# Output gates of a hybrid decoder step: full-precision products replaced by three products of rounded halves

### What does this kernel compute?

```python
def rmsnorm(y, g):            # y * rsqrt(mean(y*y) + 1e-6) * g
    return grouped_rmsnorm(y, g, 1)
...
    x = x + hier_moe(rmsnorm(x, lw['g_ffn']), ...)
    e = rmsnorm(p.astype(x.dtype) @ lw['w_ple_proj'], lw['g_ple'])
    x = x + jax.nn.sigmoid(rmsnorm(x, lw['g_ple_gate']) @ lw['w_ple_gate']) * e
...
y_prompt = rmsnorm(xp, g_final)
y_sample = rmsnorm(xs, g_final)
```

### What was edited?

GpSimd, idle in this stage before, makes each gate's weights into a rounded high half (a copy to fp32r) and a low half (weights minus high half, rounded). The halves lie in other pairs of the weight ring: the high half in the pair four places on, the low half over the weights themselves. ScalarE makes the high half of each input block (`hTR`) with the gain, before it squares the block; VectorE makes the low half (`hT_lo`) in one operation in place of the multiplication that made `hT`. A gate is then 24 single-pass products: high by high, high by low and low by high. TensorE waits for GpSimd's low half of the block instead of for the weights' landing. The tensors `wb`, `wb2`, `wb3a` and `wb3` get a second name of type fp32r at the same place.

```diff
+        def gate_block(j, part):
+            m = j // 2 + (4 if part == "hi" else 0)
+            home = ((wb, wbR), (wb2, wb2R), (wb3a, wb3aR))[0 if m < 3 else 1 if m < NPR else 2][part != "w"]
+            pair = home[:, 2 * m:2 * m + 2] if m < 3 else home[:, (2 * m - 4) % 6:(2 * m - 4) % 6 + 2] if m < NPR else home[:, m - NPR]
+            return pair.rearrange("p u a b -> p (u a b)").rearrange("p (k c) -> p k c", k=KC)[:, :, (j % 2) * P:(j % 2 + 1) * P]
+        hT_lo = wb3R[:].rearrange("p m u a b -> p (m u a b)")[:, 0:KC * T].rearrange("p (k t) -> p k t", k=KC)
...
# GpSimd, behind its last work
+            for j in range(8):
+                if j % 2 == 0:
+                    pool.wait_ge(w_land[j // 2], n_loops * (8 * LS) + 16)
+                    pool.wait_ge(w_free.sem, w_free.at(n_loops, (-5, -4, -3, -3)[j // 2]))
+                    pool.sem_inc(gate_room, 1)
+                    pool.wait_ge(gate_room, j // 2 + 1)
+                eng.tensor_copy(gate_block(j, "hi"), gate_block(j, "w")).then_inc(gate_hi, 1)
+                pool.wait_ge(gate_hi, j + 1)
+                eng.tensor_tensor(gate_block(j, "lo"), gate_block(j, "w"), gate_block(j, "hi").bitcast(F32), ALU.subtract).then_inc(gate_lo, 1)
...
# ScalarE
             for j in X3:
                 act.wait_ge(dve_end.sem, dve_end.at(f"x3_{j}"))
+                act_f(hTR[:, j, :], xT[:, j, :], ACT.Identity, scale=par[:, C_GPG + j:C_GPG + j + 1]).then_inc(act_end.sem, 1)
                 ch.step(act_f(sq[:, j, :], xT[:, j, :], ACT.Square, scale=1.0 / 32), act_end, f"sg{j}")
...
# VectorE
+            def low_input(p):
+                for j in (p, p + 4):
+                    dve.wait_ge(act_end.sem, act_end.at(f"hg{j}"))
+                    if j == 0:
+                        dve.wait_ge(w_free.sem, w_free.at(n_loops, -2))
+                    v.scalar_tensor_tensor(out=hT_lo[:, j, :], in0=xT[:, j, :], scalar=par[:, C_GPG + j:C_GPG + j + 1],
+                                           in1=hTR[:, j, :].bitcast(F32), op0=ALU.mult, op1=ALU.subtract).then_inc(dve_end.sem, 1)
             for p in range(4):
                 dve.wait_ge(cmb_ready.sem, cmb_ready.at(n_loops, p + 1))
                 for h in range(2):
                     j = p + 4 * h
                     ch.step(v.tensor_tensor(xT[:, j, :], xT[:, j, :], LAST[2 * p + h][:, 0:T], ALU.add), dve_end, f"x3_{j}")
-                for h in range(2):
-                    j = p + 4 * h
-                    v.tensor_scalar(hT[:, j, :], xT[:, j, :], par[:, C_GPG + j:C_GPG + j + 1], None, ALU.mult).then_inc(dve_end.sem, 1)
+                if p > 0:
+                    low_input(p - 1)
+            low_input(3)
...
# TensorE
             def gate(j):
-                if j % 2 == 0:
-                    pe.wait_ge(w_land[j // 2], n_loops * (8 * LS) + 16)
+                pe.wait_ge(gate_lo, j + 1)
                 if j >= 2:
                     pe.wait_ge(dve_end.sem, dve_end.at(f"t{j - 2}"))
-                w = wpair(j // 2).rearrange("p (k c) -> p k c", k=KC)[:, :, (j % 2) * P:(j % 2 + 1) * P]
+                hi, lo, out = gate_block(j, "hi"), gate_block(j, "lo"), GB[j % 2][:, 0:T]
                 for n, k in enumerate(X3):
                     if j == 0:
-                        pe.wait_ge(dve_end.sem, dve_end.at(f"hg{k}"))
-                    ins = mm(GB[j % 2][:, 0:T], w[:, k, :], hT[:, k, :], start=(n == 0), stop=(n == KC - 1))
+                        pe.wait_ge(dve_end.sem, dve_end.at(f"lo{k}"))
+                    mm(out, hi[:, k, :], hTR[:, k, :], start=(n == 0), stop=False)
+                    mm(out, hi[:, k, :], hT_lo[:, k, :], start=False, stop=False)
+                    ins = mm(out, lo[:, k, :], hTR[:, k, :], start=False, stop=(n == KC - 1))
                 ins.then_inc(gate_done, 1)
```

More of the change, by code:

```diff
@@ L177, in sbe, with two_types @@
             return moe.enter_context(nc.sbuf_tensor(name, shape, dt))
-        wb = sb("wb", [P, 6, KC, P])
+        def two_types(names, shape, stack):
+            first = ExitStack()
+            plain = first.enter_context(nc.sbuf_tensor(names[0], shape, F32))
+            first.close()
+            return plain, stack.enter_context(nc.sbuf_tensor(names[1], shape, F32R))
+        wb, wbR = two_types(("wb", "wbR"), [P, 6, KC, P], ctx)
         wr = sb("wr", [P, KC, 20])
@@ L234, in build @@
         mixer.close()
-        wb3a = sbe("wb3a", [P, 2, 2, KC, P])
+        wb3a, wb3aR = two_types(("wb3a", "wb3aR"), [P, 2, 2, KC, P], moe)
         smalls = ExitStack()
@@ L256, in build @@
         rsF = sbe("rsF", [P, 3])
-        wb2 = sbe("wb2", [P, 6, KC, P])
+        wb2, wb2R = two_types(("wb2", "wb2R"), [P, 6, KC, P], moe)
         halves = ExitStack()
@@ L260, in build @@
         halves.close()
-        wb3 = sbe("wb3", [P, 4, 2, KC, P])
+        wb3, wb3R = two_types(("wb3", "wb3R"), [P, 4, 2, KC, P], moe)
         moe.close()
@@ L439, in build @@
         pe_end = Steps(sem("pe_end"), ["grms", "yrms"])
-        act_end = Steps(sem("act_end"), [f"sg{j}" for j in X3] + ["grs"]
+        gate_hi, gate_lo, gate_room = sem("gate_hi"), sem("gate_lo"), sem("gate_room")
+        act_end = Steps(sem("act_end"), [f"{n}{j}" for j in X3 for n in ("hg", "sg")] + ["grs"]
                         + ["sig0"] + [n for j in range(1, 8) for n in (f"sy{j - 1}", f"sig{j}")] + ["sy7", "yrt", "out0", "out2", "out4"])
-        dve_end = Steps(sem("dve_end"), [n for p in range(4) for n in (f"x3_{p}", f"x3_{p + 4}", f"hg{p}", f"hg{p + 4}")] + ["t0"]
+        dve_end = Steps(sem("dve_end"), ["x3_0", "x3_4"] + [n for p in range(1, 4) for n in (f"x3_{p}", f"x3_{p + 4}", f"lo{p - 1}", f"lo{p + 3}")]
+                        + ["lo3", "lo7", "t0"]
                         + [n for j in range(1, 8) for n in (f"x4_{j - 1}", f"xg{j - 1}", f"acc{j - 1}", f"t{j}")]
@@ L704, in _ @@
                 ins.then_inc(e_sum, 1)
+            pool.wait_ge(dve_mid.sem, dve_mid.at("steps"))
+            n_loops = pool.value_load(steps[0:1, NE + XSTEPS:NE + XSTEPS + 1], min_val=2, max_val=3)
+            for j in range(8):
[7 more added lines that the diff above has]
+                eng.tensor_tensor(gate_block(j, "lo"), gate_block(j, "w"), gate_block(j, "hi").bitcast(F32), ALU.subtract).then_inc(gate_lo, 1)
         @block.scalar
```

### What did one profiled run look like?

How to read it: one execution, slowest core, us unless ns; L and a number is a source line. 1 busy time by engine, 2 the same in 40 slices (tenths; PEclk the granted TensorE clock), 3 DMA queues, 4 the chain that set the end, 5 groups by cost and what they waited for, 6 DMA issues and landing times.

```text
span 989.8 us, 16549 instructions
## 1 busy us (share of the span) xinstructions
PE 878.4 (89%) x5345; PEld 670.8 (68%) x5345; DVE 590.7 (60%) x1092; ACT 418.3 (42%) x720; POOL 172.3 (17%) x220
## 2 busy tenths in 40 slices
PE   6589899888989898899967999977999999999996
PEld 4478879878878887878857998765434444344474
DVE  2786777878787877878786552275324333243454
ACT  2457574565656547475656332164111111111142
POOL 0035233251422424134220000041000000000000
PEclk9879997999999899798978999977999999999998
DMA  7154461725527372461727531971999999999601
GB/s 205 43 122 128 116 188 46 211 75 142 144 64 201 85 196 79 114 177 52 215 68 218 167 106 42 301 288 43 359 396 391 396 391 396 393 396 393 223 1 48
DMA packets 208603, 188.54 MB, mean 190 GB/s; under 512 B 8000, under 2 KB 166392, under 8 KB 208568
## 3 DMA queue, kind: packets, MB, share of 16 engines
q1 hardware_dynamic: 206116, 186.53, 58.7%
q10 hardware_dynamic: 2452, 1.57, 0.6%
HBM read 176.88 MB, written 11.21 MB: 190 GB/s over the span
## 4 chain that ended last, share of the span: by engine, by line
PE 58%; DVE 17%; issue 12%; ACT 7%; POOL 2%; DVEq 1%; DMA 1%; POOLq 0%; SPq 0%; ACTq 0%
PE bank L1794 12%; PE bank L1822 6%; PE bank L1656 5%; PE bank L1756 4%; PE bank L1489 3%; PE bank L1842 3%; PE bank L1491 3%; PE bank L1490 3%; PE bank L1685 3%; PE bank L1562 2%; PE bank L1660 2%; DVE cv L1099 2%; DVE wlo L1032 2%; PE bank L1750 2%; DVE arena L1217 2%
## 5 line engine op out<-in xcount | busy, mean ns | idle before, releaser
L1489 PE MATMUL bank<-h_hi,whi 128*128 128x288 f32 x640 | 205.1, 320 | 25.1 <-DVE wlo L1032 25.0
L1490 PE MATMUL bank<-h_lo,whi 128*128 128x288 f32 x640 | 196.9, 308 | 0.0
L1491 PE MATMUL bank<-h_hi,wlo 128*128 128x288 f32 x640 | 196.4, 307 | 0.0
L1489 PEld LDWEIGHTS bank<-h_hi,whi 128*128 128x128 f32 x640 | 128.7, 201 | 36.6 <-DVE wlo L1032 31.4
L1386 DVE TENSOR_TENSOR xT<-xT,bank 128x288 f32<-128x288 f32 x128 | 49.5, 449 | 151.8 <-PE bank L1756 151.8
L1490 PEld LDWEIGHTS bank<-h_lo,whi 128*128 128x128 f32 x640 | 128.7, 201 | 0.9
L1491 PEld LDWEIGHTS bank<-h_hi,wlo 128*128 128x128 f32 x640 | 128.3, 200 | 0.0
L734 ACT ACTIVATE whi<-wb 128x1024 fp32r<-128x1024 f32 x82 | 86.9, 1060 | 89.2 <-PE bank L1491 76.6
L1032 DVE TENSOR_TENSOR wlo<-wb,whi 128x1024 fp32r<-128x1024 f32 x82 | 107.0, 1306 | 23.5 <-ACT whi L734 16.5
L959 ACT ACTIVATE Gs<-bank 128x512 f32<-128x512 f32 x16 | 9.6, 597 | 145.4 <-PE bank L1794 145.4
L1822 PE MATMUL bank<-wb,a_T 128*64 128x512 f32 x256 | 58.5, 598 | 4.7 <-DVE a_T L1395 4.7
(11 more groups left out here) (377 smaller groups left out, 1609.5 us busy)
## 6 DMA issues: line engine op xcount, KB each, us to landing
wb<-in_w SPq DMA_DIRECT2D x80, 1024.0 KB, 11.6
wb<-in_w_in SPq DMA_DIRECT2D x80, 512.0 KB, 3.9
wb3a<-in_w SPq DMA_DIRECT2D x16, 1024.0 KB, 11.5
arena<-in_state_ssd SPq DMA_DIRECT2D x16, 512.0 KB, 5.6
out_new_ssd_s<-arena SPq DMA_DIRECT2D x16, 512.0 KB, 6.1
wb<-in_w_br_ssd SPq DMA_DIRECT2D x16, 512.0 KB, 3.9
wb<-in_w_br_lru SPq DMA_DIRECT2D x8, 512.0 KB, 4.2
wb<-in_w_out SPq DMA_DIRECT2D x8, 512.0 KB, 4.3
```

The source lines that it names most:

```text
L1489: mm(bP[i % 2][:, 0:T], hi, h_hi[:, k, :], start=(k == 0), stop=False)
L1490: mm(bP[i % 2][:, 0:T], hi, h_lo[:, k, :], start=False, stop=False)
L1491: ins = mm(bP[i % 2][:, 0:T], lo, h_hi[:, k, :], start=False, stop=(k == KC - 1))
```

### What were the times without the change?

| | before |
|---|---|
| time, median of three runs | 986.37 us |
| time of the profiled execution | 991.62 us |
| its span | 989.8 us |
| TensorE matmul busy | 878.4 us (89%) |
| VectorE busy | 590.7 us (60%) |
| ScalarE busy | 418.3 us (42%) |
| GpSimd busy | 172.3 us (17%) |
| TensorE's share of the chain that ended last | 58% |

### What was expected?

The prediction took TensorE as the limit in the last stage. Gates -6.2, later squares +2.0 and transpose wait +0.8 summed to -3.4 us, with a forecast of 983.0 us, range 980.0 to 987.5 us.

### Faster or slower?

New time over old: 1.0086, so slower.

| | before | after |
|---|---|---|
| time, median of 20 runs each | 988.05 us (982.83 to 993.99) | 996.47 us (992.03 to 1002.53) |
| ratio to before, with its 95% interval | | 1.0086 (1.0070 to 1.0102) |
| time of the profiled execution | 991.62 us | 999.26 us |
| its span | 989.8 us | 997.4 us |
| VectorE busy | 590.7 us | 607.8 us |

The kernel became 0.9% slower, some 8.5 us. The profiled spans differ by 7.6 us, but the stage begins 0.6 us earlier in the trace after, so the last stage itself is 8.2 us longer.

The account below looks back on a forecast made before the run.

Parts of the forecast that it names:

- The splits lie off the path.: Last stage: GpSimd's splits, 3.5 us per block and 28 us for eight from about 923 us, delay nothing; last wanted near 971.
- The way in which the prediction saw the time end slower: GpSimd needs 7 us per block, eighth low half ready at 979.5 us, TensorE waits, about 991 us; slower by over 1%: 0.04.
- Gates of 24 single-pass products at 0.13 us each: Output gates on TensorE: 3.1 us each instead of 3.88, 0.78 less; eight give back 6.2 us.
- The wait of the first transposes for the norm's factor and the first sigmoid: First row transpose, behind a now shorter second gate, waits for the later factor and sigmoid: an estimated 0.8 us more.
- The doubled ScalarE work ahead of the gates: 16 ScalarE operations instead of 8 from the first added block; the sum of squares ends some 2.0 us later.
- The sum without the failed step: Last stage in total: gates -6.2, squares +2.0, transpose wait +0.8, giving -3.4 us, with the splits costing nothing.

### Why was the prediction wrong?

The main cause of the measured outcome: GpSimd's casts and subtractions of the weights hold VectorE's operations on whole blocks whose operands all lie in SBUF, and VectorE's queue, not TensorE, then sets when the last experts' output is added to the activations, with which the part behind the experts begins. From the start of the last but one expert's second product to the end, the changed kernel takes 80.8 us, before 72.6; this stretch is called the last stage below. With GpSimd's part cut to an eighth and all else of the change in place it takes 69.0 us, so this one effect costs 11.8 us in a change that otherwise gives 3.6. That kernel ran in 982.63 us, ratio to before 0.9947 (0.9916 to 0.9977). The changed kernel has 1.0086.

Point by point:

- "The splits lie off the path." This is the step that failed. The prediction followed GpSimd's results: they are ready long before TensorE wants them, and so they were, with the eighth low half done at 953.0 us and TensorE's eighth gate starting after 983 us. It did not follow what GpSimd's operations do to VectorE while they run. The splits begin at 924.5 us, when VectorE still has the last expert step's work ahead of it: the weights that put the expert's rows back to their tokens, and the matching of tokens to slots for a next step, all in SBUF. These operations took 12.3 us more than before. Before, VectorE had stood idle there for only 2.6 us, and the first added block came 9.9 us later. Then the first low halves of the inputs were held (3.8 us for two in place of 0.95), and the stretch from the first added block to the end of the sum of squares took 10.8 us where it takes 8.5 with GpSimd's part cut to an eighth, another 2.3 us. Of the 12.3 us, 8.2 are the matching, whose result nothing reads, since no step follows; no run leaves it out.
- The way in which the prediction saw the time end slower, GpSimd needing 7 us per block because it and VectorE disturb each other, had the disturbance but the wrong victim. GpSimd took 3.6 us per block (3.5 forecast), since a short VectorE operation delays it by at most 0.23 us. VectorE lost up to 2.1 us at one of its operations.
- Gates of 24 single-pass products at 0.13 us each: right. A gate with its transposes took 3.51 us in place of 4.21, against 3.4 forecast, at the full 2.4 GHz. At that rate eight gates give back 5.6 us, not 6.2.
- The wait of the first transposes for the norm's factor and the first sigmoid, forecast at 0.8 us: 0.7 us with GpSimd's part cut to an eighth.
- The doubled ScalarE work ahead of the gates, forecast at 2.0 us: 1.6 us with GpSimd's part cut to an eighth (8.5 us from the first added block to the end of the sum of squares, 6.9 before).
- The sum without the failed step, -3.4 us: the kernel with GpSimd's part cut to an eighth is 3.6 us shorter than before in the last stage. That this is so close is in part luck: the gates gave back 0.6 us less than forecast, the squares cost 0.4 us less, and 0.4 us came from the kernel's end, for which the sum had no term. With the two halves filled with constants, GpSimd busy just as long but reading nothing, the last stage is 3.5 us shorter in the one trace; the median of ten runs, 986.73 us, doesn't part that kernel from the one before (ratio 0.9993, 0.9960 to 1.0027).
- The clock had no part on the path of the changed kernel. It did fall, to 0.66 of full speed in the window 935 to 940 us, after TensorE had waited 4.27 us for a held VectorE operation; the second product of the last expert step took 5.29 us there instead of 3.65. But TensorE was done with the experts' output at 944.5 us and VectorE's slot matching at 947.1, so VectorE still came last. With GpSimd's casts and subtractions put alone into the kernel before (1001.13 us, ratio 1.0133) it did count: there the sum of squares ran in part at the lower clock and took 6.37 us in place of 4.31.

The rule that bears on this stands in the Trainium skill, "SBUF — State Buffer", section "Who interferes with whom": the pair of ports that VectorE shares with GpSimd is held for a whole instruction by whichever starts first. The traces agree in three ways: with the casts and subtractions, the slot matching's `pick` (two SBUF inputs) took 2.04 us in place of 0.48; beside fills it took 0.48; and the additions with one operand in PSUM took 0.45 us beside either.

### What carries over to other kernels?

Work moved to an idle GpSimd is not free because its result is early: look at what VectorE has to do in the same microseconds, and where GpSimd reads SBUF, price each VectorE operation on a whole block without a PSUM operand at the length of the GpSimd operation beside it. Long GpSimd operations next to many short VectorE ones were a costly pairing, since one VectorE operation got through per GpSimd operation: here small ones of 0.35 to 0.52 us took 1.2 to 2.5 us on average. Whether shorter pieces of the same total, or the same work at another time, would cost less, no run here shows. Before putting such work into a stretch, find in the trace how much idle time VectorE has there behind the operations that would be held (here 2.6 us against 12.3), and whether any of those operations does work that nothing reads.

### What did the runs show of the hardware that was not expected?

- The holding is lopsided. Eight casts and eight subtractions of GpSimd slowed from 1.04 and about 2.36 us to at most 1.27 and 2.44 us, while VectorE's operations with two inputs of 256 columns went from 0.48 to 2.04 us on average.
- Fills by GpSimd, which only write, hold VectorE operations with one SBUF input and an SBUF output (0.35 to 0.90 us on average, and a copy from 0.31 to 1.02 us, beside fills of 0.95 us) but not those with two SBUF inputs (0.48 and 0.52 us, unchanged).
- TensorE's granted clock stood at 0.50 of full speed, its lower level of 1.2 GHz, in the window 950 to 955 us after 6.1 us without a product. It cost nothing on the path, because TensorE waited for ScalarE's last square either way: the products end 0.8 us after that square, as with GpSimd's part cut to an eighth, at full clock. In the kernel before with GpSimd's work alone added, the same level, after 7.3 us without a product, did cost some 2.1 us. The Trainium skill tells of this in "TensorE: Matmul & The Clock Gate", part 1 on the clock gate: half rate after idle time. These windows agree.
